# First input projection of a two-block transformer: another order of its units and steps

## The chip, the cores and the metric

The kernel runs as one program on 1 core of one Trainium2 chip. The metric is the device time of one execution in microseconds. Before the change three runs gave 1263.35, 1260.20 and 1263.27 us, median 1263.27.

## What is computed

x has 256 tokens of 1024 features. The first block is applied once, then the second block in two layers (l = 0, 1). All is float32. The first block, cut to what matters:

```python
h = rms_norm(x, norm_mix_g)
qa, ka, va, qc, kc, vc, rx, rgate, gates = split(h @ w_in)        # 1024 x 8192
ya = moba_attention(qa, ka, va)             # 8 heads of 64, causal, ALiBi (one block of 256)
xr = causal_dwconv(rx, rg_conv_w, rg_conv_b)                      # 4 taps
r, i = sigmoid(xr @ w_a + b_a), sigmoid(xr @ w_x + b_x)           # 16 blocks of 64
a = exp(-8 * r * softplus(-rg_lambda))
b = sqrt(1 - a**2) * i * xr
yb = scan(h_t = a_t * h_(t-1) + b_t) * gelu(rgate)
yc = rms_norm(diff_attention(qc, kc, vc, lam)) * (1 - lam_init)   # 4 heads, two softmaxes each
g = sigmoid(gates + b_gate)                                       # three branches
x = x + (g0 * (ya @ w_a) + g1 * (yb @ w_b) + g2 * (yc @ w_c)) @ w_out
x = x + (gelu(u_gate) * u_val) @ ffn_down       # u = 3-tap conv of rms_norm(x) @ ffn_up
```

A layer of the second block has a projection into a pool mixer, an attention over a window of 128 with sinks and partial rope, a gated 3-tap convolution and gates, then a merge, an output projection and an FFN, with layer norms. Its rope needs tables of sine and cosine of the positions, computed once.

## The kernel before

Activations lie as tiles of 128 features by 256 tokens. Weights come as **units**: one unit is the weight tile (128 output features, up to 8 blocks of 128 inputs), 512 KB. A unit passes SP (a DMA into one of three raw buffers), ACT (a copy rounded to the short format, whi), DVE (the rest, wlo = raw - whi) and PE (three products for each of 8 blocks, 24 matmuls: whi by xhi, whi by xlo, wlo by xhi). Its result lies in one of three PSUM banks, and ACT copies it out (the "eviction"); tiles of rx get their convolution taps by DVE there.

The stages follow each other: win1 (64 units), merge1 (16), wout1, up1, down1, and for each layer win2, wout2, up2, down2. All engines run their programs in order and meet by semaphores; no scheduler moves anything. `schedule()` is the table of what is woven into the units: `at(n, step)` puts a step behind unit n in the program of each engine that has a part in it. In one slot ACT does the eviction of unit n, `weights` steps, whi of unit n+3, then the other steps; DVE does the `weights` of slot n+1, wlo of unit n+3, then the other steps; the list `order` sorts steps within a slot (rg_split, rg_scan, turn_v, rope, values, weights, scores, then all others). PE does unit n and then its steps.

The steps: `turn_v` transposes v. `scores` has q by k on PE, scale, ALiBi and maximum on DVE (with a table that POOL scales for each head) and the exps on ACT, for two heads (or both maps of one difference head). `weights` divides on DVE, transposes on PE, and ACT copies the result to probT. `values` is the product with v. `rg_gates t` is, for tile t of xr, two products on PE, tanh on ACT and products on DVE; sigmoid is taken as tanh of the half. In before, the decay a is made by a reciprocal of 1 + tanh (`rg_recip`, L1580), the square roots of all eight tiles are one ACT instruction (`rg_roots`, L840), then for each tile `rg_input` (POOL), `rg_scan` (DVE, then the product with the gelu on POOL, L579) and `rg_split` (ACT and DVE, high and low part). `diff_stats` sums squares over a head by products with a matrix of ones (L1210), ACT takes roots and DVE one reciprocal of 128x1024 (L1559). The units of win1 are q, k, v of both attentions (0 to 23), rx (24 to 31), rgate (32 to 39) and the 24 gates (40 to 63); attention steps stand at slots 12 to 37, the difference norm at 38 and 39, rg_gates at 40 to 47, the scan at 50 to 59.

## Time and profile before

| | us |
|---|---|
| runs, median | 1263.27 |
| the profiled execution, its own time | 1262.84 |
| its span (first to last instruction) | 1261.0 |
| PE busy | 1217.1 |
| DVE busy | 861.9 |
| ACT busy | 704.8 |
| POOL busy | 400.3 |
| mean granted clock of TensorE | 0.984 |

The span begins with the program's first instruction; the time of the execution is 1.8 us longer. Matmuls overlap, so that a busy PE is not yet PE at its peak. A row of the timeline gives the start, the time from the first start to the last end of the merged instructions, and in brackets the idle time before them and what ended it. In the span, win1's matmuls run from 15 to 255 us, merge1 begins at 255.4, and the projections of the second block begin near 540 and 900 us.

### The profile page before, as it was taken

The numbers are of one execution on the slowest core, as the hardware profiler recorded it, in microseconds if no ns is written. First come the engines' busy times: TensorE is split into PE (matmuls) and PEld (weight loads), VectorE is DVE, ScalarE is ACT, GpSimd is POOL, SyncE is SP. The second block draws the span as 40 slices with busy tenths as digits, with TensorE's granted clock in tenths as the row PEclk, the third lists the DMA queues.
The fourth block names the chain that finished last, engine by engine and source line by source line (L and its number), as shares of the span: only waits on it lengthen the run. The fifth ranks groups of instructions, "written<-read, shape, count | busy, mean of one in ns | idle before, by whom it ended". The sixth has DMA issues, their size and how long they took to land. (4 is left out here: it accounts for less than half of the span.)

```text
span 1261.0 us, 27167 instructions
## 1 busy us (share of the span) xinstructions
PE 1217.1 (97%) x10208; PEld 1191.2 (94%) x10208; DVE 861.9 (68%) x1457; ACT 704.8 (56%) x1221; POOL 400.3 (32%) x376
## 2 busy tenths in 40 slices
PE   8999979799999999999999999999999999999997
PEld 8998879799999999998999999999998999999997
DVE  6667677577777754677577777755767677777755
ACT  4665557445666654566545666644466545666642
POOL 3021001723234411130146534413620338443313
PEclk9998989999999999999999999999999999999999
DMA  7643434366466666444664566665454654566662
GB/s 268 186 134 119 149 101 147 121 200 192 146 198 189 193 188 188 160 152 135 184 201 134 162 189 197 186 193 176 136 165 136 186 182 133 185 185 192 190 186 83
DMA packets 60288, 212.70 MB, mean 169 GB/s; under 512 B 6688, under 2 KB 7968, under 8 KB 60064
## 3 DMA queue, kind: packets, MB, share of 16 engines
q1 hardware_dynamic: 60192, 211.39, 54.7%
q8 instruction: 65, 1.06, 0.4%
q14 instruction: 31, 0.25, 0.1%
HBM read 210.31 MB, written 1.05 MB: 168 GB/s over the span
## 5 line engine op out<-in xcount | busy, mean ns | idle before, releaser
L1350 DVE TENSOR_TENSOR wlo<-raw,whi 128x1024 fp32r<-128x1024 f32 (+1 forms) x400 | 490.1, 1226 | 291.0 <-ACT whi L702 288.0
L1026 PE MATMUL bank<-xhi,whi 128*128 128x256 f32 x2240 | 637.2, 284 | 13.4 <-DVE wlo L1350 11.9
L1027 PE MATMUL bank<-xlo,whi 128*128 128x256 f32 x2240 | 624.6, 279 | 0.0
L1028 PE MATMUL bank<-xhi,wlo 128*128 128x256 f32 x2240 | 624.6, 279 | 0.0
L702 ACT ACTIVATE whi<-raw 128x1024 fp32r<-128x1024 f32 (+1 forms) x400 | 415.5, 1040 | 153.9 <-PE bank L1028 144.0
L1026 PEld LDWEIGHTS bank<-xhi,whi 128*128 128x128 f32 x2240 | 424.2, 189 | 23.8 <-DVE wlo L1350 16.3
L1028 PEld LDWEIGHTS bank<-xhi,wlo 128*128 128x128 f32 x2240 | 425.2, 190 | 0.0
L1027 PEld LDWEIGHTS bank<-xlo,whi 128*128 128x128 f32 x2240 | 424.3, 189 | 0.6
L603 POOL TENSOR_TENSOR fprod<-ugate,uval 128x256 f32<-128x256 f32 x66 | 95.6, 1449 | 211.0 <-DVE uval L1697 205.4
L1026 PE MATMUL bank<-fhi,whi 128*128 128x256 f32 x528 | 148.8, 282 | 0.9 <-POOL flo L592 0.6
L1028 PE MATMUL bank<-fhi,wlo 128*128 128x256 f32 x528 | 148.2, 281 | 0.0
L1027 PE MATMUL bank<-flo,whi 128*128 128x256 f32 x528 | 148.2, 281 | 0.0
L617 POOL TENSOR_TENSOR u<-u,tmp 128x256 f32<-128x256 f32 x48 | 54.4, 1133 | 218.2 <-DVE tmp L1652 216.2
L1026 PE MATMUL bank<-yhi,whi 128*128 128x256 f32 x384 | 107.1, 279 | 0.2
L1028 PE MATMUL bank<-yhi,wlo 128*128 128x256 f32 x384 | 106.5, 277 | 0.0
L1027 PE MATMUL bank<-ylo,whi 128*128 128x256 f32 x384 | 106.5, 277 | 0.0
L1028 PEld LDWEIGHTS bank<-fhi,wlo 128*128 128x128 f32 x528 | 101.2, 192 | 0.0
L1026 PEld LDWEIGHTS bank<-fhi,whi 128*128 128x128 f32 x528 | 99.1, 188 | 1.3 <-issue 0.8
L1027 PEld LDWEIGHTS bank<-flo,whi 128*128 128x128 f32 x528 | 99.1, 188 | 0.1
L954 ACT ACTIVATE fhi<-fprod 128x256 f32 (+1 forms) x66 | 27.6, 418 | 95.2 <-POOL fprod L603 95.2
L1026 PEld LDWEIGHTS bank<-yhi,whi 128*128 128x128 f32 x384 | 72.1, 188 | 0.6 <-DVE ylo L1641 0.6
L1028 PEld LDWEIGHTS bank<-yhi,wlo 128*128 128x128 f32 x384 | 72.5, 189 | 0.0
(198 smaller groups left out, 1296.4 us busy)
## 6 DMA issues: line engine op xcount, KB each, us to landing
raw<-in_w_win SPq DMA_DIRECT2D x140, 512.0 KB, 3.6
raw<-in_w_up SPq DMA_DIRECT2D x132, 512.0 KB, 3.6
raw<-in_w_down SPq DMA_DIRECT2D x48, 448.0 KB, 3.5
raw<-in_w_merge SPq DMA_DIRECT2D x32, 512.0 KB, 4.2
raw<-in_w_out SPq DMA_DIRECT2D x24, 512.0 KB, 3.6
raw<-in_w_down SPq DMA_DIRECT2D x24, 512.0 KB, 3.5
x<-in_x SPq DMA_DIRECT2D x4, 256.0 KB, 4.0
rgw<-in_rg_w SPq DMA_DIRECT2D x1, 1024.0 KB, 10.1
```

The source lines that it names most:

```text
L603: pool.tensor_tensor(tile(fprod, t % 3), tile(ugate, t % 3), tile(uval, t % 3), ALU.mult).then_inc(product, 1)
L617: ins = pool.tensor_tensor(m, m, branch_part(base, t, branch), ALU.add)
L702: act.activation(whi[:, n % RING, 0:blocks * P], raw[:, n % RING, 0:blocks * P], ACT.Copy).then_inc(split_hi, 1)
L954: act.activation(tile(fhi, t, it, 3), tile(fprod, t % 3), ACT.Copy).then_inc(f_hi, 1)
L1026: pe.matmul(ps, whi[:, slot, w], hi, start=first, stop=False)
L1027: pe.matmul(ps, whi[:, slot, w], lo, start=False, stop=False)
L1028: return pe.matmul(ps, wlo[:, slot, w], hi, start=False, stop=last)
L1350: dve.tensor_tensor(wlo[:, n % RING, w], raw[:, n % RING, w], whi[:, n % RING, w].bitcast(f32), ALU.subtract) \
```

## The change

The units of win1 are taken in another order (`PLAN1`): q/k tile, rx tile, alternating, for 16 units; then v and the difference heads' q, k, v; then rgate and gates. The recurrence's steps stand at slots 6 to 31, ahead of and between the attentions; its last product (now a step of its own, `rg_hidden`) and split at 42 to 50. A pair of heads is begun every three units instead of every two. The decay is an ACT exp, and the drive is made from it by two DVE products, with no reciprocal; the intermediate tiles lie where gates go later, and their evictions wait for that. `rg_gelu` moves from slot 48 to 41. The difference norm sums squares in single columns (`diff_sums`, 8 products of one column), with a root and a reciprocal of 128x8, diagonal matrices by POOL (`diff_recip`) and a product with ones for each head that spreads the inverse over the features (`diff_spread`). The rope tables are computed in down1 of the first block instead of slots 2 to 8. In win2 of both layers `weights` and `values` stand one unit later.

```diff
+PLAN1 = sum([[t, 24 + t] for t in range(KT)], []) + list(range(8, 24)) + list(range(32, WIN1))
...
-    phase("win1", "w_win1", WIN1, (8,))
+    start["win1"] = 0
+    units += [("w_win1", t, 0, 8) for t in PLAN1]
...
-    b = START["win1"]
+    for n, name in enumerate(("prepare_scalars", "prepare_exps", "prepare_series", "prepare_sum", "prepare_softplus")):
+        at(1 + n, name)
+    for t in range(KT):
+        at(6 + 2 * t, "rg_gates", t)
+    at(22, "rg_roots",)
+    for t in range(KT):
+        at(23 + t, "rg_input", t)
+        at(24 + t, "rg_scan", t)
+        at(42 + t, "rg_hidden", t)
+        at(43 + t, "rg_split", t)
     for half in range(NQT):
-        at(b + 12 + half, "turn_v", 0, half)
+        at(21 + half, "turn_v", 0, half)
+        at(33 + half, "turn_v", 1, half)
     for pair in range(MOBA_H // 2):
-        at(b + 13 + 2 * pair, "scores", pair)
+        at(23 + 3 * pair, "scores", pair)
         for i in range(2):
-            at(b + 15 + 2 * pair + i, "weights", 2 * pair + i)
-        at(b + 17 + 2 * pair, "values", 2 * pair)
-    for half in range(NQT):
-        at(b + 24 + half, "turn_v", 1, half)
-    for h, n in enumerate((25, 28, 31, 33)):
-        at(b + n, "scores", MOBA_H // 2 + h)
-        at(b + n + 3, "weights", MOBA_H + h)
-        at(b + n + 4, "values", MOBA_H + h)
-    for t in range(KT):
-        at(b + 40 + t, "rg_gates", t)
-    at(b + 38, "diff_stats",)
-    at(b + 39, "diff_norm",)
-    for t in range(KT):
-        at(b + 41 + t, "rg_recip", t)
-    at(b + 48, "rg_gelu",)
-    at(b + 49, "rg_roots",)
-    for t in range(KT):
-        at(b + 50 + t, "rg_input", t)
-        at(b + 51 + t, "rg_scan", t)
-        at(b + 52 + t, "rg_split", t)
+            at(25 + 3 * pair + i, "weights", 2 * pair + i)
+        at(27 + 3 * pair, "values", 2 * pair)
+    for h in range(DIFF_H):
+        at(35 + 3 * h, "scores", MOBA_H // 2 + h)
+        at(38 + 3 * h, "weights", MOBA_H + h)
+        at(39 + 3 * h, "values", MOBA_H + h)
+    at(41, "rg_gelu",)
+    at(49, "diff_sums",)
+    at(50, "diff_recip",)
+    for h in range(DIFF_H):
+        at(51 + 2 * h, "diff_spread", h)
+        at(52 + 2 * h, "diff_norm", h)
+        at(53 + 2 * h, "diff_low", h)
...
-                at(b + 11 + 4 * pair + i, "weights", w + i)
-            at(b + 13 + 4 * pair, "values", w)
+                at(b + 12 + 4 * pair + i, "weights", w + i)
+            at(b + 14 + 4 * pair, "values", w)
...
-    b = START["win1"]
-    for i, name in enumerate(("prepare_scalars", "prepare_turns", "prepare_angles", "prepare_sines", "prepare_series",
-                              "prepare_sum", "prepare_softplus", "prepare_cosines")):
-        at(b + 1 + i, name)
...
+        DECAY, ROOT = GATE1 + KT, GATE1 + 2 * KT
...
-                pool.wait_ge(rg_recip, t + 1)
                 pool.wait_ge(rg_in, t + 1)
                 pool.wait_ge(rg_root, 1)
-                xr = u1[:, XR + t, :]
-                link(pool.tensor_tensor(xr, xr, u1[:, KC + t, :], ALU.mult))
-                link(pool.tensor_tensor(xr, xr, u1[:, VA + t, :], ALU.mult))
-                pool.tensor_scalar(u1[:, QA + t, :], u1[:, KC + t, :], 2.0, -1.0, ALU.mult, ALU.add).then_inc(rg_driven, 1)
-
-            def step_rg_scan(t):
+                xr, decay = u1[:, XR + t, :], u1[:, DECAY + t, :]
+                link(pool.tensor_tensor(xr, xr, u1[:, ROOT + t, :], ALU.mult))
+                pool.tensor_scalar(decay, decay, -1.0, 1.0, ALU.mult, ALU.add).then_inc(rg_driven, 1)
+
+            def step_diff_recip():
+                pool.wait_ge(diff_inverse, 1)
+                for h in range(DIFF_H):
+                    for half in range(NQT):
+                        ins = pool.tensor_scalar(u1[:, VC + h, half * P:half * P + P], ident, stats[:, 2 * h + half:2 * h + half + 1], None,
+                                                 ALU.mult)
+                    ins.then_inc(diff_diag, 1)
+
+            def step_rg_hidden(t):
                 pool.wait_ge(rg_state, t + 1)
                 pool.wait_ge(rg_gelu, 1)
-                pool.tensor_tensor(u1[:, XR + t, :], u1[:, VA + t, :], u1[:, RGATE + t, :], ALU.mult).then_inc(rg_hidden, 1)
-
-            STEPS = {"scores": step_scores, "pool_sums": step_pool_sums, "rg_input": step_rg_input, "rg_scan": step_rg_scan}
+                pool.tensor_tensor(u1[:, XR + t, :], u1[:, ROOT + t, :], u1[:, RGATE + t, :], ALU.mult).then_inc(rg_hidden, 1)
...
+            def step_prepare_exps():
+
+                act.wait_ge(prep, 2)
+                act.activation(small[:, SP2:SP2 + KT], small[:, SP2:SP2 + KT], ACT.Exp, scale=-1.0).then_inc(lam_exp, 1)
+                act.activation(small[:, LAMS + 2:LAMS + 4], small[:, LAMS:LAMS + 2], ACT.Exp).then_inc(lam_exp, 1)
...
+            def step_diff_sums():
                 act.wait_ge(diff_sum, 1)
-                act.activation(u1[:, VC + 2:VC + 4, :].rearrange("p a s -> p (a s)"), ps_out[:], ACT.Sqrt, scale=1.0 / P,
-                               bias=eps_col(RMS_EPS)).then_inc(diff_root, 1)
-
-            def step_diff_norm():
-                for h in range(DIFF_H):
-                    act.wait_ge(diff_y, h + 1)
-                    act.activation(yhi[:, 12 + h, :], u1[:, QC + h, :], ACT.Copy).then_inc(diff_hi, 1)
...
+                if t == 0:
+                    act.wait_ge(soft_ready, 1)
+                act.wait_ge(rg_tanh, 3 * t + 1)
+                act.activation(u1[:, ROOT + t, :], tmp[:, t % 2, :], ACT.Tanh, scale=small[:, SP2 + t:SP2 + t + 1],
                                bias=small[:, SP2 + t:SP2 + t + 1]).then_inc(rg_tanh, 1)
+                act.activation(u1[:, DECAY + t, :], tmp[:, t % 2, :], ACT.Exp, scale=small[:, SPN + t:SPN + t + 1],
+                               bias=small[:, SPN + t:SPN + t + 1]).then_inc(rg_tanh, 1)
...
-                act.wait_ge(copied, 4 * KT)
+                act.wait_ge(copied, COPIED1[39])
                 act.activation(u1[:, RGATE:RGATE + KT, :], u1[:, RGATE:RGATE + KT, :], ACT.Gelu_apprx_tanh).then_inc(rg_gelu, 1)
 
             def step_rg_roots():
-                act.wait_ge(rg_tanh, 2 * KT)
-
-                act.wait_ge(diff_lo, DIFF_H)
-                act.activation(u1[:, VA:VA + KT, :], u1[:, QA:QA + KT, :], ACT.Sqrt).then_inc(rg_root, 1)
+                act.wait_ge(rg_in, KT)
+                act.activation(u1[:, ROOT:ROOT + KT, :], u1[:, ROOT:ROOT + KT, :], ACT.Sqrt, scale=0.25).then_inc(rg_root, 1)
...
+                    if DECAY <= place < ROOT:
+                        act.wait_ge(rg_state, place - DECAY + 1)
+                    elif place >= ROOT:
+                        act.wait_ge(rg_hidden, place - ROOT + 1)
+                    act.activation(u1[:, place, :], ps, ACT.Tanh, scale=0.5,
+                                   bias=small[:, HBG + place - GATE1:HBG + place - GATE1 + 1]).then_inc(copied, 1)
...
+                    if name == "down1" and i == 3 and isinstance(it, int):
+                        step_prepare_sines()
+                        load_sqrt()
...
+            def step_diff_sums():
                 pe.wait_ge(diff_sq, DIFF_H)
-                pe.wait_ge(out_read, 8)
                 for h in range(DIFF_H):
-                    ps = (ps_misc, ps_out)[h // 2][:, (h % 2) * S:(h % 2) * S + S]
-                    mm = pe.matmul(ps, ones[:], u1[:, KC + h, :], start=True, stop=True, skip_group_check=True)
-                    if h == 1:
-                        mm.then_inc(misc_done, 1)
+                    for half in range(NQT):
+                        mm = pe.matmul(ps_turn[:, 2 * h + half:2 * h + half + 1], u1[:, KC + h, half * P:half * P + P], ones[:, 0:1],
+                                       start=True, stop=True, skip_group_check=True)
                 mm.then_inc(diff_sum, 1)
+
+            def step_diff_spread(h):
+                pe.wait_ge(diff_diag, h + 1)
+                pe.matmul(diff_bank(h)[:, 0:S], ones[:], u1[:, VC + h, :], start=True, stop=True).then_inc(diff_spread, 1)
...
+                link(dve.tensor_scalar(small[:, SPN:SPN + KT], small[:, SP2:SP2 + KT], -2.0, None, ALU.mult))
...
+            def step_diff_norm(h):
+                dve.wait_ge(diff_spread, h + 1)
+                o = u1[:, QC + h, :]
+                dve.scalar_tensor_tensor(o, o, small[:, G08:G08 + 1], diff_bank(h)[:, 0:S], ALU.mult, ALU.mult).then_inc(diff_y, 1)
+
+            def step_diff_low(h):
+                dve.wait_ge(diff_hi, h + 1)
+                low(ylo[:, 12 + h, :], u1[:, QC + h, :], yhi[:, 12 + h, :], diff_lo)
 
             def step_rg_gates(t):
                 dve.wait_ge(misc_read, MISC[("rg_gates", t)] + 1)
-                xr = u1[:, XR + t, :]
-
-                dve.scalar_tensor_tensor(xr, tmp[:, 2 + t % 2, :], 1.0, xr, ALU.add, ALU.mult).then_inc(rg_in, 1)
-
-
-            def step_rg_recip(t):
-                dve.wait_ge(rg_tanh, 2 * t + 2)
-                rec = u1[:, KC + t, :]
-                link(dve.tensor_scalar(rec, u1[:, QA + t, :], 1.0, None, ALU.add))
-                dve.reciprocal(rec, rec).then_inc(rg_recip, 1)
+                xr, decay = u1[:, XR + t, :], u1[:, DECAY + t, :]
+                dve.scalar_tensor_tensor(xr, tmp[:, 2 + t % 2, :], 1.0, xr, ALU.add, ALU.mult).then_inc(rg_mixed, 1)
+                dve.wait_ge(rg_mixed, t + 1)
+                dve.wait_ge(rg_tanh, 3 * t + 3)
+                link(dve.scalar_tensor_tensor(xr, decay, 1.0, xr, ALU.add, ALU.mult))
+                dve.scalar_tensor_tensor(decay, decay, 1.0, u1[:, ROOT + t, :], ALU.add, ALU.mult).then_inc(rg_in, 1)
...
-                dve.tensor_tensor_scan(u1[:, VA + t, :], u1[:, QA + t, :], u1[:, XR + t, :], 0.0, ALU.mult, ALU.add).then_inc(rg_state, 1)
+                dve.tensor_tensor_scan(u1[:, ROOT + t, :], u1[:, DECAY + t, :], u1[:, XR + t, :], 0.0, ALU.mult, ALU.add).then_inc(rg_state, 1)
...
+                    if name == "down1" and isinstance(it, int):
+                        if i == 1:
+                            step_prepare_turns()
+                        elif i == 2:
+                            step_prepare_angles()
+                        elif i == 4:
+                            step_prepare_cosines()
```

The order in which ACT meets the Gelu (before: units 47 to 49; `ACT_TABLE_LOAD` switches the set of functions, L888 is the eviction of a gate tile, L702 is whi, L834 the Gelu, L840 the roots):

```order
L826 ACTIVATE tmp<-bank,small 128x256
L827 ACTIVATE tmp<-bank,small 128x256
L829 ACTIVATE u<-tmp,small 128x256
L888 ACTIVATE u<-bank,small 128x256
L702 ACTIVATE whi<-raw 128x1024
L834 ACT_TABLE_LOAD
L834 ACTIVATE u<-u 128x2048
L888 ACTIVATE u<-bank,small 128x256
L702 ACTIVATE whi<-raw 128x1024
L840 ACT_TABLE_LOAD
L840 ACTIVATE u<-u 128x2048
L888 ACT_TABLE_LOAD
```

and in the change (units 41 to 44; L798 is the exps of scores, L849 the Gelu, L906 the eviction of a gate tile, L716 whi, L818 and L819 values of a difference head, L857 rg_split, L810 probT):

```order
L798 ACTIVATE prob,small<-prob,small 128x256
L849 ACT_TABLE_LOAD
L849 ACTIVATE u<-u 128x2048
L906 ACTIVATE u<-bank,small 128x256
L716 ACTIVATE whi<-raw 128x1024
L818 ACTIVATE u<-bank 128x256
L819 ACTIVATE u<-bank 128x256
L906 ACTIVATE u<-bank,small 128x256
L716 ACTIVATE whi<-raw 128x1024
L857 ACTIVATE yhi<-u 128x256
L906 ACTIVATE u<-bank,small 128x256
L810 ACTIVATE probT<-bank 128x384
```

The Gelu stands behind the exps of a difference head instead of behind a tile of gates.

DVE at units 41 to 43 of before (L1350 is wlo, L1573 rg_gates, L1579 and L1580 rg_recip):

```order
L1350 TENSOR_TENSOR wlo<-raw,whi 128x1024
L1573 SCALAR_TENSOR_TENSOR u<-tmp,u 128x256
L1579 TENSOR_SCALAR u<-u 128x256
L1580 RECIPROCAL u<-u 128x256
L1350 TENSOR_TENSOR wlo<-raw,whi 128x1024
L1573 SCALAR_TENSOR_TENSOR u<-tmp,u 128x256
L1579 TENSOR_SCALAR u<-u 128x256
L1580 RECIPROCAL u<-u 128x256
L1350 TENSOR_TENSOR wlo<-raw,whi 128x1024
L1573 SCALAR_TENSOR_TENSOR u<-tmp,u 128x256
L1579 TENSOR_SCALAR u<-u 128x256
L1580 RECIPROCAL u<-u 128x256
```

and in the change (units 41 to 44; L1545 ends the scores, L1372 is wlo, L1558 to L1569 are the weights of a difference head, L1376 a low part):

```order
L1545 TENSOR_SCALAR small<-small 128x2
L1372 TENSOR_TENSOR wlo<-raw,whi 128x1024
L1558 RECIPROCAL small<-small 128x2 x2
L1564 TENSOR_SCALAR small<-small 128x2
L1566 TENSOR_SCALAR prob<-prob,small 128x128
L1569 SCALAR_TENSOR_TENSOR prob<-prob,small 128x128
L1566 TENSOR_SCALAR prob<-prob,small 128x256
L1569 SCALAR_TENSOR_TENSOR prob<-prob,small 128x256
L1372 TENSOR_TENSOR wlo<-raw,whi 128x1024
L1376 TENSOR_TENSOR ylo<-u,yhi 128x256
L1372 TENSOR_TENSOR wlo<-raw,whi 128x1024
L1376 TENSOR_TENSOR ylo<-u,yhi 128x256
```

The weights of the difference head stand directly behind one wlo.

DVE in win2 of layer 0, before (behind the scores of the third pair; L1611 to L1614 gated_conv, L1354 low parts, L1533 to L1542 weights):

```order
L1611 TENSOR_SCALAR u<-zpad,vec 128x256
L1613 SCALAR_TENSOR_TENSOR u<-zpad,vec,u 128x256 x2
L1614 TENSOR_TENSOR u<-u 128x256
L1354 TENSOR_TENSOR ylo<-u,yhi 128x256
L1533 TENSOR_TENSOR small<-small 128x2
L1534 RECIPROCAL small<-small 128x2
L1542 TENSOR_SCALAR prob<-prob,small 128x128
L1542 TENSOR_SCALAR prob<-prob,small 128x256
L1350 TENSOR_TENSOR wlo<-raw,whi 128x1024
```

and in the change (L1631 to L1634, L1376, L1557 to L1566; L1372 is wlo):

```order
L1631 TENSOR_SCALAR u<-zpad,vec 128x256
L1633 SCALAR_TENSOR_TENSOR u<-zpad,vec,u 128x256 x2
L1634 TENSOR_TENSOR u<-u 128x256
L1376 TENSOR_TENSOR ylo<-u,yhi 128x256
L1372 TENSOR_TENSOR wlo<-raw,whi 128x1024
L1376 TENSOR_TENSOR ylo<-bank,yhi 128x256
L1557 TENSOR_TENSOR small<-small 128x2
L1558 RECIPROCAL small<-small 128x2
L1566 TENSOR_SCALAR prob<-prob,small 128x128
L1566 TENSOR_SCALAR prob<-prob,small 128x256
L1372 TENSOR_TENSOR wlo<-raw,whi 128x1024
```

One wlo and the low part of values have come in between.

## Rows read from the trace of the kernel before

**Rows 1.** The page: engine totals, and TensorE's granted clock in 40 slices, in tenths.
```profile
PE 1217.1 (97%) x10208; PEld 1191.2 (94%) x10208; DVE 861.9 (68%) x1457; ACT 704.8 (56%) x1221; POOL 400.3 (32%) x376
...
PEclk9998989999999999999999999999999999999999
```

**Rows 2.** Waits of PE, 18 to 256 us: total, times, longest.
```profile
PE bank L1026 <- DVE wlo L1350: 9.7, 7, 2.4
PE bank L1222 <- ACT tmp L827: 6.6, 1, 6.6
PE bank L1178 <- DVE prob L1545: 4.4, 2, 2.9
```

**Rows 3.** Stretches: length, PE busy (instructions), PEclk, DMA share, GB/s.
```profile
18.40:53.80 35.40, 35.40 (x300) 1.00 0.62 188
...
114.40:121.30 6.90, 6.90 (x36) 0.57 0.48 152
...
129.00:134.90 5.90, 5.83 (x36) 0.71 0.49 130
...
214.40:230.00 15.60, 15.54 (x120) 0.89 0.54 169
```

**Rows 4.** Timeline of PE: start, length, line, idle time before and its releaser.
```profile
72.13 0.55 PE L1178 MATMUL bank<-const,prob 128*128 128x128 f32 x3
...
76.31 0.49 PE L1178 MATMUL bank<-const,prob 128*128 128x128 f32 x3
...
114.37 0.90 PE L1178 MATMUL bank<-const,prob 128*128 128x128 f32 x3 [2.92 <-DVE prob L1545]
...
121.28 0.81 PE L1198 MATMUL bank<-probT,u 128*128 128x256 f32 x4
```

**Rows 5.** Groups by line and shape, 18 to 257 us: busy us, mean ns, idle.
```profile
L829 ACT ACTIVATE u<-tmp,small 128x256 f32<-128x256 f32 x8 | 4.8, 604 | 0.0
...
L1725 DVE SCALAR_TENSOR_TENSOR u<-bank,vec,u 128x255 f32<-128x255 f32 x8 | 3.8, 480 | 6.8 <-ACT u L883 6.8
...
L1559 DVE RECIPROCAL u<-u 128x1024 f32<-128x1024 f32 x1 | 6.6, 6552 | 1.4 <-ACT u L813 1.4
...
L545 POOL TENSOR_SCALAR table<-const 128x384 f32<-128x384 f32 x16 | 19.3, 1213 | 97.1 <-DVE small L1521 96.8
...
L574 POOL TENSOR_SCALAR u<-u 128x256 f32<-128x256 f32 x8 | 3.2, 406 | 0.7
```

**Rows 6.** Timeline of ACT, a pair's exps, and the Gelu with its table.
```profile
60.65 0.40 ACT L782 ACTIVATE prob<-prob,small 128x128 f32<-128x128 f32 x1 [1.56 <-DVE small L1521]
...
62.42 0.37 ACT L886 ACTIVATE u<-bank 128x256 f32<-128x256 f32 x1
...
201.58 1.05 ACT L702 ACTIVATE whi<-raw 128x1024 fp32r<-128x1024 f32 x1
202.65 1.28 ACT L834 ACT_TABLE_LOAD   x1
203.94 1.92 ACT L834 ACTIVATE u<-u 128x2048 f32<-128x2048 f32 x1
```

**Rows 7.** Timeline of DVE, weights of a difference head, then wlo.
```profile
126.90 0.36 DVE L1534 RECIPROCAL small<-small 128x2 f32<-128x2 f32 x2
...
128.94 1.22 DVE L1350 TENSOR_TENSOR wlo<-raw,whi 128x1024 fp32r<-128x1024 f32 x1
```

**Rows 8.** Waits of PE, 548 to 613 us; timeline of DVE before 581.65.
```profile
PE bank L1178 <- DVE prob L1542: 3.0, 3, 1.4
...
579.41 0.42 DVE L1614 TENSOR_TENSOR u<-u 128x256 f32<-128x256 f32 x1
...
581.05 0.55 DVE L1542 TENSOR_SCALAR prob<-prob,small 128x128 f32<-128x128 f32 x2
```

**Rows 9.** Timeline of PE: sums of one column, and diff_stats.
```profile
9.13 0.58 PE L1083 MATMUL bank<-ones,dev 128*128 128x1 f32 x4
...
155.15 1.89 PE L1210 MATMUL bank<-u,ones 128*128 128x256 f32 x8
```

94 lines of the change are left out of this document (42 added, 52 removed).

## The prediction

> **What bounds the kernel now.** I read the page first: PE 97% busy, and a granted clock that is below full in the early slices [rows 1]. An engine that is always busy leaves only two things to win: stretches in which it waits, and stretches in which it runs at the lower of its two clocks (2.4 and 1.2 GHz). So next came the waits of PE over the first input projection (18 to 256 us), where the reader is to see that three causes make up 20.7 us: 9.7 for low parts of weights, 6.6 for one tile of the gates, 4.4 for attention weights [rows 2]. Then the stretches behind these waits: in an undisturbed stretch 300 matmuls take 35.4 us (0.118 each, 2.83 for a unit of 24) at clock 1.00; behind the waits the clock is 0.57 (in two stretches, of 6.9 and 6.4 us), 0.71 (5.9) and 0.89 (15.6) [rows 3], where one of the two at 0.57 stands for both. Length times missing clock is 3.0 + 2.8 + 1.7 + 1.7 = 9.2 us. Directly: transposes, scores and a unit take 4.18 us at full clock (72.13 to 76.31) and 6.91 behind the wait that ends at 114.37 (to 121.28) [rows 4], which is 2.7 where the product said 3.0. I scale by that and take 8.4 us. Elsewhere PE hardly waits, but for 3.0 us in the second block's projection [rows 8]; layer 1 repeats the pattern, and I take it as equal: 6 us for both.
>
> **Why it waits there.** Everything queues in order. ACT writes whi of unit n+3 behind unit n's eviction, DVE subtracts wlo behind that, and PE needs wlo when it starts unit n+3. What stands in front of either delays PE, once it is more than about two units (5.7 us) late. In before that happens at the reciprocal over four tiles of the difference norm (6.55 us) [rows 5], at the weights of a difference head behind the taps of the convolution (2.04 us of DVE, 126.90 to 128.94) [rows 7], and in the closed loop POOL, DVE, POOL, ACT, DVE of the scan.
>
> **Part 1, the recurrence first.** Units alternate between q/k tiles and rx tiles; rg_gates stands at every second unit from 6 to 20. For two units and one rg_gates DVE has two wlo at 1.22 [rows 7], three taps at 0.48 [rows 5] and three products as wide, 5.3 us; ACT two whi at 1.05 [rows 6], two evictions and two tanh of about 0.5, the tanh of 0.60 [rows 5] and the exp, which I put at the same 0.60 since its operands are the same (bounds 0.40, the exp of half the width in rows 6, and twice that), 5.3 us. PE has 5.67 plus 0.8 of gates (two products of the shape of which four take 1.5 in rows 9; bounds 0.7 and 1.0). Both fit under 6.5 us. DVE waits in each rg_gates for ACT's exp; whi and wlo of unit n+3 stand ahead of it, so only what follows is late, and my count leaves 1.1 us or more before each unit. The prepare steps of units 1 to 5 stand beside taps now; there too the count leaves 1.1 us, since the rope tables have gone. The reciprocals vanish from DVE, the scan is between attention steps and its product (rg_hidden) comes 18 units later: no closed loop. So the 9.7 and 6.6 us go, and with the taps gone from the difference heads the 4.4 too: -20.7, and -8.4 for the clock.
>
> **Part 2, what comes late instead.** Three places, each counted from the end of the unit named.
> (a) Units 22 and 23, ACT: v's transpose, a table load (1.28), the roots (1.92) [rows 6] (the lengths are those of the Gelu of the same width), a second load and the exps of scores (1.77, 60.65 to 62.42). From the end of unit 22: roots until 5.0, eviction and whi of 26 until 6.3, the load beside DVE's wlo until 7.5, DVE's logits until 9.1, the exps until 10.15. PE wants weights 0 at 9.9 and weights 1 at 13.2; DVE has them at 10.05 and 14.0, the latter behind wlo of 27 and the first scan. 0.2 + 0.8 = 1.0 us.
> (b) Unit 41, ACT: eviction, probT, whi of 44 (until 1.9); DVE's wlo until 3.0, its logits until 4.7; the exps end at 5.7; then the gelu, 1.28 + 1.92 less overlap, until 8.85. Only now come the eviction of 42 and whi of 45 (until 10.2), DVE's wlo of 45 (11.35) and, behind it, weights 10 with 2.0 us [rows 7]: ready at 13.3. PE is there at 10.25: 1.35 for transposes and scores (4.18 less a unit), 0.6 for values (0.81 with its tail), three units of 2.83 [rows 4]. A wait of 3.05 us, and by the stretch of rows 4, where the same transposes, scores and unit stood behind a wait of 2.92, 2.7 us of slow clock: 5.8.
> (c) Unit 49: diff_sums (1.8), then ACT's root between two loads, unit 50, whi and wlo of 53, rg_split's low part, the reciprocal of 128x8 (7.8), POOL's diagonals. POOL shows no such operation; the nearest rows are a product with scalars over 128x256 at 0.41 and the tables of 128x384 at 1.21 [rows 5], so two diagonals lie between 0.4 and 2.4, and I take 0.7, by the nearer size: 8.6 against PE's arrival at 7.3. A wait of 1.3 us (bounds 1.0 and 3.0). The wait of 1.5 (4.4 less 2.9) [rows 2] had a slow stretch behind it, shorter ones in the scan hardly (rival 2 has the rows), so I add nothing.
> Sum of the three: 8.1 us.
>
> The Trainium skill (ScalarE: Activation LUTs, section "What ACT_TABLE_LOAD costs") says that each switch of the set costs a drain of about 1.38 us beside the load. The trace disagrees: the load starts 0.02 us after the whi before it has ended, and the Gelu 0.01 us after the load [rows 6]. By the rule (a) would grow by two drains and (b) by one, some 4 us in all, and the time would be 1244; that lies inside rival 2.
>
> **Part 3, PE's own work.** diff_stats (8 records, 1.9 us with the tail under which the next unit starts, 1.5 in place [rows 9]) goes. diff_sums has 16 records of one column, at 0.11 each by the spacing of the same shape (0.44 for four) [rows 9]: 1.8. Four spreads have the shape of the four products that went, but stand apart, each with a tail of its own: 1.6. +1.9 us, all on PE's path.
>
> **Part 4, weights one unit later in the second block.** In before the wait (581.65) stands behind gated_conv, whose last product ends at 579.83, and its low part; the scaling of the weights ends at 581.60 [rows 8], 8.7 us after unit 17. In the new order DVE has the wlo of 21 (whose whi stands behind gated_conv's copy on ACT, until 8.7) and a values low part ahead of weights 4: wlo until 9.9, low part 10.2, weights 11.1 us after unit 17, with PE there at 10.6. So 0.5 us of each of the four large waits stays, 2.0 of 6. -3.8 us (bounds 0 and -6).
>
> **Part 5, rope tables in down1.** ACT has two loads at 1.28 [rows 6] and two sines of 0.60 at most, 3.8 us, at the fourth unit; DVE ten products of 0.48 at most in two units and two more later. PE's slack is two units (some 5.3 us) less the 2.3 of whi and wlo, so 3.0 us, and what ACT is late beyond that it can make up while PE runs two units. Nothing, up to +1. The three-unit stride of the first attentions adds no PE work; DVE's work for three units there is about 9.4 us (three wlo, logits, weights, low part, three scans) against 11 of PE (8.5 and the 2.5 that two units of the old stride show beside theirs).
>
> **Sum.** 1262.84 - 20.7 - 8.4 + 8.1 + 1.9 - 3.8 = 1239.9; I say 1240. The profiled execution lies 0.4 us under the median of the three runs (1263.27), so it is taken as it stands. About 0.3% (3.8 us) is what a measurement of this kernel tells from no change.
>
> **Rivals.**
> 1. None of the new waits happens: PE is never late in either place, the clock stays full. 1262.84 - 29.1 + 1.9 - 6 = 1229.6. For it: my three places all hang on 1 to 3 us at the end of a long count, and in before nothing in rows 2 lies in the first attentions, whose stride was shorter. Against: the gelu's 3.1 us on ACT stand in the order between exps and whi, whatever else moves. Chance 0.18.
> 2. More waits of the same kind. The margins of 1.1 us in units 3 to 12 are used up, or each wait of 1.3 us costs the clock 1.7 us as the one before 129.07 did [rows 3], and (b) throws units 45 to 47 late. Three more such events at 1.3 + 1.7 and 1.7 for (c): +10.7, so 1250.6. For it: waits here have come with a slow stretch in four cases. Against: the last six waits of the scan, 1.2 us on average [rows 2], left the slice from 221 to 252 us at nine tenths or more [rows 1]. Chance 0.22.
> 3. Slower: the recurrence closes a loop among PE, ACT and DVE over eight rounds, because ACT may not begin rg_gates t before DVE has ended t-2 (tmp has two buffers), and DVE waits for the exp. If everything were serial, a round would be ACT 2.0, DVE 1.5, PE 0.8 and the 5.3 of the other DVE work, 9.6 us instead of 6.5: 25 us for eight rounds, and with the slow clock of such waits (2.7 each) 46: 1286. It decides from a round of about 9.4 us on. Against: whi and wlo stand ahead of the waiting instruction. Chance 0.03.
> 4. No change: the waits move and come back in the same size (within 3.8 us); needs 23 us more than I found. Chance 0.04.
> The forecast, 1235 to 1246 by itself, has 0.53.
>
> **Numbers.** Faster 0.93, same 0.04, slower 0.03. The range reaches to rival 1 and to rival 2: 1230 to 1250 holds the forecast and about half of each, 0.8.
>
> **What would show it.** Right: PE's waits for wlo in 18 to 235 us fall from 9.7 to under 2; no wait behind the first rg_gates; one wait of about 3 us for attention weights right behind the Gelu (near 170 us) with a clock near 0.6 after it; merge1 begins near 236 instead of 255; four waits near 0.5 in the second block. Wrong: no wait behind the Gelu (rival 1); many waits in the first 60 us (rival 3), or a clock under 0.9 over whole slices (rival 2). No other stage should change its length by over 1 us.

## The result, and the profile after

The changed kernel takes 1254.47 us (median of five runs, 1248.09 to 1257.82) against 1263.27: a ratio of 0.9926, 95% interval [0.9902, 0.9949]. In a second job it was 0.9919 [0.9904, 0.9933]. So it is faster by 0.7 to 0.8%, and 14.5 us slower than the forecast of 1240. The profiled execution is the fastest of the five: 1248.09 us, span 1246.3, which is 14.75 us below that of before. All single numbers below come from this one and its counterpart, if no other run is named; they can explain 8 us of the miss, and not the 6.4 us from this execution to the median.

The page after; its rows answer to [rows 1]. PE has the same share, and the low digits of the clock at the front are one fewer.

```profile
PE 1220.6 (98%) x10224; PEld 1196.0 (96%) x10224; DVE 851.9 (68%) x1458; ACT 709.0 (57%) x1229; POOL 400.8 (32%) x376
...
PEclk9999989999999999999999999999999999999999
```

Waits of PE from 14 to 240 us, the counterpart of [rows 2] (total, times, longest):

```profile
PE bank L1200 <- DVE prob L1569: 3.9, 1, 3.9
PE bank L1200 <- DVE prob L1566: 2.5, 3, 1.4
PE bank L1235 <- POOL u L585: 1.7, 1, 1.7
PE bank L1048 <- POOL xlo L650: 1.1, 1, 1.1
```

The 9.7 us for wlo, the 6.6 for the gates' tile and the old 4.4 for attention weights are gone. What came instead stands at the three places (a), (b), (c) of the forecast. The projection (first matmul to the first of merge1) fell from 240.44 to 224.21 us: -16.2, forecast -19.1.

Place (b), behind the Gelu. First PE, which answers to [rows 4], then ACT and DVE, which lead up to it (start, length, idle time in brackets):

```profile
174.39 0.90 PE L1200 MATMUL bank<-const,prob 128*128 128x128 f32 x3 [3.86 <-DVE prob L1569]
175.22 1.66 PE L1189 MATMUL bank<-u 64*128 64x128 f32 x8
176.80 0.58 PE L1048 MATMUL bank<-xhi,whi 128*128 128x256 f32 x1
177.18 0.41 PE L1049 MATMUL bank<-xlo,whi 128*128 128x256 f32 x1
...
181.62 0.81 PE L1220 MATMUL bank<-probT,u 128*128 128x256 f32 x4
```

```profile
165.82 0.19 ACT L798 ACTIVATION_READ_ACCUMULATOR prob<-prob,small 128x1 f32 x1
166.03 1.28 ACT L849 ACT_TABLE_LOAD   x1
167.32 1.92 ACT L849 ACTIVATE u<-u 128x2048 f32<-128x2048 f32 x1
169.15 0.46 ACT L906 ACTIVATE u<-bank,small 128x256 f32<-128x256 f32 x1
169.50 1.05 ACT L716 ACTIVATE whi<-raw 128x1024 fp32r<-128x1024 f32 x1
```

```profile
170.59 1.32 DVE L1372 TENSOR_TENSOR wlo<-raw,whi 128x1024 fp32r<-128x1024 f32 x1 [5.64 <-ACT whi L716]
...
173.85 0.48 DVE L1569 SCALAR_TENSOR_TENSOR prob<-prob,small 128x256 f32<-128x256 f32 x1
```

Read from below: PE gets the weights at 174.39, because DVE scales them behind a wlo that it can begin at 170.59, because ACT wrote its whi at 169.50, behind table load and Gelu. From 174.39 to 181.62 transposes, scores and a unit take 7.23 us at a mean granted clock of 0.54, where 4.18 is the full-speed length [rows 4].

So far the forecast is short by 3 us. The other 5 are in the stages behind, which do the same work as before. Take three pairs of merge units and the nine gate units between and behind them in the second block's first layer, 360 matmuls of one form, first in before and then in after:

```profile
612.93:653.73 40.80, 40.80 (x362) 1.00 0.62 194
```

```profile
596.32:638.72 42.40, 42.40 (x363) 1.00 0.61 186
```

PE waits for nothing, the granted clock is 1.00 in both, and yet 1.6 us more pass: 40.80/360 = 113.3 ns from one start to the next, 42.40/360 = 117.8. Nearly all projection matmuls of all profiles have one of these two distances (here: the **pitch**), and a stretch of them without an interruption (no distance over 120 ns) has the same one throughout. Of the distances that are one or the other, 3612 of 9112 were slow (117.8) in before (40%) and 5588 of 9183 after (61%). 1976 more at 4.5 ns are 8.9 us.

### The profile page after: what moved, and what is told of

Read it like the earlier page. It is cut to its first block and busy times, and to the rows that moved or that the text cites. A ratio compares the mean times of both kernels' runs of the same rounds, so it can differ in the third digit from the quotient of the medians.

```text
span 1246.3 us, 27229 instructions
## 1 busy us (share of the span) xinstructions
PE 1220.6 (98%) x10224; PEld 1196.0 (96%) x10224; DVE 851.9 (68%) x1458; ACT 709.0 (57%) x1229; POOL 400.8 (32%) x376
## 3 DMA queue, kind: packets, MB, share of 16 engines
HBM read 210.31 MB, written 1.05 MB: 170 GB/s over the span
## 5 line engine op out<-in xcount | busy, mean ns | idle before, releaser
L1372 DVE TENSOR_TENSOR wlo<-raw,whi 128x1024 fp32r<-128x1024 f32 (+1 forms) x400 | 493.6, 1235 | 307.7 <-ACT whi L716 304.7
L716 ACT ACTIVATE whi<-raw 128x1024 fp32r<-128x1024 f32 (+1 forms) x400 | 415.7, 1040 | 153.3 <-PE bank L1050 144.2
```

The costliest lines, as they stand in the source:

```text
L716: act.activation(whi[:, n % RING, 0:blocks * P], raw[:, n % RING, 0:blocks * P], ACT.Copy).then_inc(split_hi, 1)
L1372: dve.tensor_tensor(wlo[:, n % RING, w], raw[:, n % RING, w], whi[:, n % RING, w].bitcast(f32), ALU.subtract) \
```

## The experiments

Theory at the outset: the waits behave as forecast, and the rest of the gain went into the pitch. Rivals: the pitch follows from what DVE, ACT and the DMAs do beside it; or the profile's differences are chance. Every ratio is to runs of the kernel before on the same chip; the medians of before were 1261 to 1266 us.

### Both kernels again

No edit. 

> The changed kernel, not edited, in a second job. Theory A: the 8 to 9 us that the change lost against its forecast are in the pitch of the projection matmuls (128x128 by 128x256), which holds one of two values for a whole unbroken stretch of them, 113.3 or 117.8 ns, and is drawn when a stretch begins. The first profile of this kernel has 5518 of 9091 at the slower one (61%). If the draw hangs on the order of instructions alone, the same stretches have the same pitch again, and the span is 1246 within 2 us. If it hangs on small differences of timing too, as the five times from 1248 to 1258 suggest, the share of slow ones lies elsewhere between 45 and 90%, and the span moves by 4.5 us for each 1000 of them. Rival B, the pitch is set by what DVE, ACT and the DMAs do beside it: the same stages have the same pitch, whatever the start of the stretch was. Median time expected by either: 1248 to 1258.

> The kernel before, not edited, profiled once more. Its first profile has about 39% of the matmuls at the slow pitch. Theory A (drawn at each start, with some chance in it): the share is another one, 30 to 60%, and the span moves from 1261 by 4.5 us for each 1000 matmuls more or fewer. Rival B: the same stages slow, span within 1 us of 1261. A third reading, that all differences between profiles are noise of the chip: no relation between span and share.

| | median us | ratio | span | slow share |
|---|---|---|---|---|
| before, first profile | 1263.27 | | 1261.0 | 40% |
| before again | 1262.08 | 1.0004 [0.9993, 1.0014] | 1257.5 | 41% |
| after, first profile | 1254.47 | 0.9926 | 1246.3 | 61% |
| after again | 1251.99 | 0.9919 [0.9904, 0.9933] | 1249.6 | 68% |

The share belongs to the kernel more than to the run. Many stretches have the same pitch in both profiles of a kernel; others differ (the first output projection and up1 together have 518 slow of 1248 in one and 1169 in the other, and are 149.92 and 152.75 us long). So both readings of theory A hold in part. Against rival B there is so far only that the neighbours are no slower: DVE's wlo takes 1.22 us beside either pitch, ACT's whi 1.05. The runs below decide it, since they add nothing but products on PE.

One more thing differs between the two profiles of before: its first projection takes 240.44 us at a mean granted clock of 0.95 in the first and 237.52 at 0.97 in the second. So some 3 us of what the changed kernel wins there depend on which execution was profiled.

### One step ahead of the long stretches

A stretch has its pitch from its first matmuls on. So what stands in the interruption ahead of it may set it (theory A). The edit, at the starts of the long stretches (18 by count, though the expectations say 17):

```diff
+            def settle(ps):
+                for _ in range(1):
+                    pe.transpose(ps, ident, ident)          # or: pe.matmul(ps, ones[:], ones[:], start=True, stop=True)
...
                 begin(n, result, it, per, rper)
+                if fresh:
+                    settle(bank_of(result)[:, S:S + P])
```

> The changed kernel with one transposition of the identity (128x128, its result never read) put ahead of 17 long unbroken stretches of projection matmuls: the third unit of each output projection and each up projection, the first unit behind each loop of an up projection, the first and the nineteenth unit of each down projection, unit 58 of the first input projection, and unit 25 of the two later input projections. In the two profiles so far all 26 stretches that begin behind three transpositions alone run at 113.3 ns, whichever pitch the stretch before had, while those behind other steps take either. Theory A: the long stretches then all run at 113.3; of 5518 slow matmuls some 4500 go, 4500 x 4.5 ns = 20 us, less 17 x 0.27 = 4.6 us for the transpositions: 15 us faster than the changed kernel, span about 1231. If one transposition is not enough and merely draws anew, half the stretches are slow: span 1240 to 1250. Rival B (the pitch is set by the other engines): the stretches keep their pitch, and the kernel is 4.6 us slower than the changed one, span 1251.

> As the run with one transposition, with a plain 128x128 product of ones (fp32) at the same 17 places in its stead. It tells whether a transposition sets the pitch or any break does. Theory A: the pitch is drawn anew or flipped at each of the 17 places, so that stretches that were slow become fast and the other way round, and about half of the long ones are slow: span 1240 to 1252. If any instruction between two streams sets the fast pitch: as the transposition, about 1231. Rival B: the same pitches as in the changed kernel, 17 x 0.3 = 5 us slower, span 1251.

With the transposition: 1249.91 us, ratio 0.9901 [0.9886, 0.9916], share 67%. My expectation of 1231 failed: behind the one transposition 6 of 13 stretches were fast. With the product at the same places: 1247.77, 0.9883 [0.9867, 0.9899], share 54%, and 12 of 13 such stretches fast. That the pitch changed at all where PE alone had got an instruction speaks against rival B, which expected the same pitches. The long stretches that stayed slow began elsewhere: behind a layer norm shift, a pause, a values step.

So the product went to these places too (24 by count), and then, at 23 of them, in a width of 256 columns:

```diff
-    pe.matmul(ps, ones[:], ones[:], start=True, stop=True)
+    pe.matmul(ps, ones[:], cst("alibi", S), start=True, stop=True)    # ps 256 columns wide
```

> The changed kernel with single 128x128 products (fp32, result never read) ahead of 27 stretches: as in the run with 17 such products, where 12 of the 13 stretches that began behind one alone ran at 113.3 ns, and now also where the long slow stretches of that run began: behind the 256 column product of each layer norm shift, at unit 5 of each up projection, at unit 27 of the later input projections (in place of 25), at unit 2 of the first. Theory A2 (the pitch is set by the last instruction ahead of a stretch and how it ends: behind a single short product fast, behind a 256 column fp32 product flipped): of the 4912 slow matmuls of that run some 3000 become fast, 13.5 us off, less 8 x 0.28 us for the products: span 1236, median 1237. Rival A3 (each start draws at random, and 12 of 13 was luck): half of them slow, span 1245 to 1250. Rival B (other engines set it): 1250.

> As the changed kernel with 24 single products of 128x128, but each product 256 columns wide (ones by a constant tile), and 23 of them (none at unit 2). It tests the rule for the pitch: so far a stretch behind one 128 column product was fast 45 times in 50, and one behind a step that ends in a 256 column fp32 product (rg_gates) had the other pitch than the stretch before it 45 times in 45. Theory A2: behind the wide products the pitch flips more often than it is reset, so that about half of the long stretches are slow, share 45 to 65%, median 1248 to 1254. Rival, any single product resets it: share below 30%, median 1244 (23 products of about 0.4 us).

Narrow: 1242.48 us, ratio 0.9824 [0.9796, 0.9851], share 23%, which is 5 us short of the 1237 expected. Wide: 1254.36, 0.9940 [0.9919, 0.9961], share 53%. The start of down1 in both, narrow first (the matmuls behind it, too):

```profile
431.87 0.38 PE L1069 MATMUL bank<-ones 128*128 128x128 f32 x2
432.01 0.36 PE L1048 MATMUL bank<-fhi,whi 128*128 128x256 f32 x1
432.21 0.28 PE L1049 MATMUL bank<-flo,whi 128*128 128x256 f32 x1
```

```profile
436.25 0.59 PE L1069 MATMUL bank<-const,ones 128*128 128x256 f32 x2
436.49 0.47 PE L1048 MATMUL bank<-fhi,whi 128*128 128x256 f32 x1
436.80 0.28 PE L1049 MATMUL bank<-flo,whi 128*128 128x256 f32 x1
```

The second matmul of the stretch starts 0.20 us behind the first in one, 0.31 in the other; then the stretch runs at 113.3 or 117.8 ns. That first distance goes with the width of the product and does not tell the pitch: it is 0.20 us in the few slow stretches behind a narrow product, too. All profiles together, stretches behind one kind of step alone:

```
one 128-column product          76 of  81 fast, from either pitch before
three transpositions           209 of 216 fast, from either pitch before
values of a difference head     56 of  56 fast
one transposition                6 of  13 fast
the added 256-column product    15 of  16 slow
rg_gates, two 256-column ones  112 of 112 the other pitch than the stretch before
values of a pair of heads      114 of 123 the other pitch than the stretch before
transposes and pool_mix         21 of  22 slow
rope, one 256-column product    61 of 150 fast
diff_spread, norm shift, one    12 of  78 fast
```

The row of rg_gates is why the win1 of after alternates: eight rounds, eight flips. The rule is empirical, and the last two rows show that it is not complete: rope is a single wide product like the one that was added, and either pitch follows it. Two wide products flip, one wide one gives slow in 170 of 244 cases (the added ones and the last two rows), and a layer norm shift with a wide product behind it gave fast 4 times of 4; I have no mechanism that gives all of this.

### The two kernels at the same pitch

The 24 products in the kernel before (units 2 and 48 of win1, 26 of win2, the rest the same). 

> The kernel before with the single 128x128 products put ahead of the same stretches as in the changed kernel with 24 of them (that run was announced with 27; by count there are 24, and 18 in the earlier ones announced with 17). It compares the two kernels at nearly the same pitch: in the changed kernel the products brought the share of slow matmuls from 61 or 68% to 23% and the median from 1252.0 and 1254.5 to 1242.5. Theory: the change is worth its forecast 20 to 23 us less the 4 us of waits that came out longer, 17 to 19 us, once the pitch is alike; the kernel before has only 40% slow, so the products win it 9456 x 0.2 x 4.5 ns = 8 us and cost 24 x 0.28 = 7 us: median 1260 to 1263, and the difference to the changed kernel with products 18 to 20 us. Rival: the change itself makes the later stages slower, whatever the pitch: the difference stays at 9 to 11 us, median 1252.

1259.33 us, ratio 0.9965 [0.9946, 0.9985], share 19%. The changed kernel with the products had 0.9824 and 23%, so at nearly equal pitch the change is worth 1.41%, 17.8 us (by the two intervals some 4 us more or less), where as delivered it is worth 0.7 to 0.8%. The theory said 18 to 20, and the rival, that the change slows the later stages whatever the pitch, 9 to 11.

### Which part of the change costs the pitch

One part alone in the kernel before, and the same part undone in the changed one:

```diff
-                at(b + 11 + 4 * pair + i, "weights", w + i)
-            at(b + 13 + 4 * pair, "values", w)
+                at(b + 12 + 4 * pair + i, "weights", w + i)
+            at(b + 14 + 4 * pair, "values", w)
```

> The kernel before with one part of the change alone: weights and values of the later input projections one unit later (b+12+4p+i, b+14+4p). The forecast gave this part -3.8 us. In the first profile of the changed kernel the two projections have 1.7 us of these waits left of 5.8. Theory: the waits fall by 4.1 us, and the two projections together take 194.6 - 4.1 = 190.5 us at the same pitches; but these steps draw the pitch anew, and the stretches of 48 matmuls between them and all behind may change: median 1257 to 1260. Rival: the waits fall and come back elsewhere in the same stage (for values, behind ACT): median 1261 to 1263.

> The changed kernel with one part of the change undone: weights and values of the later input projections back at b+11+4p+i and b+13+4p. It is the counterpart of the run that makes this part alone in the kernel before, where the waits fell, all 8 merges and the output projection behind each of the later input projections went from 113.3 to 117.8 ns, the share of slow matmuls rose from 40 to 60% and the time by 2 us. Theory (these steps stand last ahead of the long stretches, and so set their pitch): merges and output projections are fast again, 5.44 and 8.16 us apiece in place of 5.65 and 8.48, the share falls from 61 to 68% to 40 to 50%, some 1800 matmuls x 4.5 ns = 8 us come back, the waits of the two stages rise from 1.7 to 5.8 us, together 3 to 4 us faster than the changed kernel: median 1248 to 1251. Rival (the slow pitch in this kernel comes from the other parts of the change): the share stays above 55%, and the kernel is 4 us slower than the changed one: 1256 to 1258.

Alone: 1264.80 us, ratio 1.0020 [1.0002, 1.0039], above both expectations, though PE's waits in these stages fall as they should (one row for the layer, as in after). Share 60%. Undone: 1247.84, ratio 0.9893 [0.9872, 0.9914], with the waits back, and so no slower than the change whole (0.9926 and 0.9919); that it is faster is likely, but the intervals overlap (the others begin at 0.9902 and 0.9904). Share 50%. The same 360 matmuls, alone and undone:

```profile
610.49:652.88 42.39, 42.39 (x362) 1.00 0.62 186
```

```profile
596.76:637.56 40.80, 40.80 (x362) 1.00 0.63 195
```

The pitch of the 46 units of this stage (its 38 and, woven into the last 17, the 8 of the merge) and the 8 of the output projection behind it, in four kernels (F fast, S slow):

```
before       SFFSFSSFSSFFFFFFFFFFFFFFFSFFFFFFFFFFFFFFFFFFFFFFSSSSSS
part alone   FFFSFSSSFFFFFFFSSFSFFFFSSSFSSSSSSSSSSSSSSSSSSSSSFSSSSS
after        FFFSFSFSFFFFFFFSSFSFFFFSSSFSSSSSSSSSSSSSSSSSSSSSFSSSSS
part undone  FFFSFSSFFFFFFFFFFFFFFFFFFSFFFFFFFFFFFFFFFFFFFFFFSSSSSS
```

This settles it for this part: with it, the 21 units from the 28th on, all merge units and the first two of the output projection among them, are slow in whichever kernel; without it they are fast. Both layers do this. Together the two stages have 310 slow matmuls in before, 1471 in after, 1442 with the part alone and 297 with it undone.

The step that stands last ahead of these units is the same in all four kernels, the last values step. What differs is the pitch ahead of it. PE in before, then in after (units left out between the rows):

```profile
599.75 0.49 PE L1178 MATMUL bank<-const,prob 128*128 128x128 f32 x3
600.08 1.03 PE L1231 MATMUL bank<-u,poolw 128*128 128x256 f32 x4
603.86 0.87 PE L1198 MATMUL bank<-probT,u 128*64 128x256 f32 x8
```

```profile
586.60 0.49 PE L1200 MATMUL bank<-const,prob 128*128 128x128 f32 x3
589.76 0.87 PE L1220 MATMUL bank<-probT,u 128*64 128x256 f32 x8
```

In before pool_mix (L1231) stands behind the last transposes and leaves a slow unit; the values flip it to fast. In after the last transposes come one unit behind pool_mix and leave a fast unit; the values flip it to slow. Both fit the counts above.

The other large block, merge1 and its output projection, does not follow this part: of their 576 matmuls 575 distances are slow in after and with the part undone, none in before and with the part alone. It comes with the changes in win1, and no run tells with which of them.

### The waits themselves

The Gelu behind the root of the difference norm, and then two more steps one unit later:

```diff
-        at(42 + t, "rg_hidden", t)
-        at(43 + t, "rg_split", t)
-    at(41, "rg_gelu",)
+        at(51 + t, "rg_hidden", t)
+        at(52 + t, "rg_split", t)
+    at(50, "rg_gelu",)
```

> The changed kernel with one step moved: the GELU of the gates from slot 41 (ahead of the last two exps) to slot 50, behind the Sqrt of the difference norm, with rg_hidden at slots 51 to 58 and rg_split at 52 to 59 in place of 42 to 49 and 43 to 50. It tests the forecast's term (b). Theory: PE's wait of 3.86 us for the weights at 174.39 goes, and so does the stretch of slow clock behind it (7.23 us for the 37 instructions from 174.39 instead of about 4.2): 6 to 7 us off, and one table load less on ACT; the first input projection ends near 232.5 in place of 239.1. Rival: the wait only moves, because DVE is behind there in any case (its 1.7 us lows of those units), and PE waits 2 to 4 us at a later weights step or for wlo: under 2 us gained. The share of slow matmuls is drawn anew at each step (60 to 70% so far in this kernel), which moves the whole by up to 3 us either way. Median expected: theory 1245 to 1248, rival 1250 to 1252.

> As the run with the GELU at slot 50, and two more steps put one unit later: diff_spread, diff_norm and diff_low at slots 52+2h, 53+2h and 54+2h (they were one earlier), and the weights and values steps of the later input projections at b+13+4p+i and b+15+4p (b+12 and b+14). It tests the forecast's term (c), 1.69 us for POOL's diagonals, and the 2.0 us that it leaves of the waits in the later projections (1.7 in the first profile: 0.56 + 0.30 and 0.57 + 0.30). Theory: 3.4 us less than with the GELU alone, median 1242 to 1245. Rival, that these waits hang on DVE's order and not on the slot: the same four waits of the later projections stay, 1.7 us less only.

Gelu moved: 1244.10 us, ratio 0.9835 [0.9808, 0.9862]; win1 takes 217.57 us in place of 223.45 and 224.21. The wait and its slow clock are gone; same transposes as at 174.39 above:

```profile
171.16 0.55 PE L1200 MATMUL bank<-const,prob 128*128 128x128 f32 x3
171.64 0.93 PE L1189 MATMUL bank<-u 64*128 64x128 f32 x8
```

All three: 1244.37, ratio 0.9822 [0.9788, 0.9856]. The wait (c) goes too (win1 215.08), but in the later projections the wait for DVE turns into one for ACT, and their first 29 units take 0.7 to 0.8 us longer (97.28 and 97.24 us against 96.44 and 96.53). So by the traces only the first of the two further steps pays; the times of the two runs can't tell them apart. Waits of PE in the first of these stages:

```profile
PE bank L1220 <- ACT probT L810: 2.1, 3, 1.0
```

Both kinds of edits together, and then the attention one unit later against the recurrence, in place of the shift in the later projections:

> The three edits of the waits (GELU at slot 50, diff_spread one unit later, weights and values of the later projections one unit later) together with the products of the run with 27 of them (the last unit of the first projection that gets one is 59 and not 58, that of the later ones 28 and not 27). If both theories hold and their gains add: 1254.5 - 9.5 - 11 to 15 = 1229 to 1234. If only the waits count: 1244. If only the pitch counts: 1237.

> The changed kernel with the whole attention of the first input projection one unit later against the recurrence (turn_v at 22 and 34, scores from 24 and 36, weights from 26 and 39, values from 28 and 40, diff_sums at 50, diff_recip at 51, diff_spread, diff_norm and diff_low at 53+2h, 54+2h and 55+2h), the GELU at 51, rg_hidden at 52 to 59 and rg_split at 53 to 60, and the 24 products. The later input projections are those of the changed kernel. It tests the forecast's term (a): PE waits 2.5 us in three weights steps at 99 to 116 us, which I put down to the roots and two table loads ahead of the first exps. Theory: with one unit more between rg_roots and the first scores 1.5 to 2.5 of these go, and with the waits (b) and (c) gone too the median is 1233 to 1235, under the 1235.9 of the run with both kinds of edits. Rival: these waits hang on DVE's load in these units (scan, scores and weights of a pair together), and stay: 1236 to 1237.

Together: 1235.90 us, ratio 0.9774 [0.9747, 0.9800], 2 us above the expected 1229 to 1234. With the attention later: 1233.79, ratio 0.9783 [0.9761, 0.9806]. The two can't be told apart by their ratios, and both beat before by about 2.2% and the changed kernel by 1.4 to 1.5%. The win1 of the second takes 213.91 us (230.54 less 16.63), with 2.0 us of waits for weights in three, where 2.5 stood: so (a) hardly falls, and my reading of it (roots and loads ahead of the exps) is not confirmed; the wlo, logits and scan that DVE has in one unit there remain as the likelier cause, not shown.

```profile
PE bank L1207 <- DVE prob L1577: 2.0, 3, 0.9
PE bank L1048 <- POOL xlo L650: 1.1, 1, 1.1
```

## Why the prediction was wrong

**The waits that go** (-20.7 and -8.4 for their clock): right for the waits. None of them is in the profile after, and no round of rg_gates holds PE up. The clock went with them, but its size hangs on the execution: the mean granted clock of win1 was 0.95 and 0.97 in the two profiles of before. ACT's exp, taken at 0.60 us, took 0.600, and the roots 1.91. The diagonals on POOL, taken at 0.35 each between 0.2 and 1.2, took 0.60 each for the two that PE waited for (0.72 is the mean of all eight, of which one took 1.57); that is (c)'s error. The rows that answer to [rows 5 and 6], from the groups of 14 to 240 us:

```profile
L585 POOL TENSOR_SCALAR u<-const,stats 128x128 f32<-128x128 f32 x8 | 5.6, 722 | 21.6 <-DVE stats L1582 21.6
...
L844 ACT ACTIVATE u<-tmp,small 128x256 f32<-128x256 f32 x8 | 4.8, 600 | 0.0
...
L853 ACT ACTIVATE u<-u 128x2048 f32<-128x2048 f32 x1 | 1.9, 1913 | 0.0
...
L1229 PE MATMUL bank<-ones,u 128*128 128x1 f32 x16 | 1.8, 245 | 0.0
```

**The new waits** (+8.1): right in place and cause for (b) and (c), too small in sum. (a) 2.5 us for 1.0; (b) 3.86 and 3.05 of slow clock (7.23 less 4.18) for 3.05 and 2.7; (c) 1.69 for 1.3. Together 11.1. Moving the Gelu won 6 to 7 us in win1, which is (b). The cause of (a) is open (the run with the attention later). Two sums of the prediction are off by 0.2 us and don't matter: PE's arrival in (b) adds up to 10.44 and not 10.25, and 6 less 2.0 in the second block is 4.0 and not 3.8.

**PE's own work** (+1.9): diff_sums took the 1.8 us that was forecast; the spreads were not measured apart.

**Weights in the second block** (-3.8): the waits fell by 4.0, from 5.7 (3.0 and 2.7) to 1.7, with the 0.5 us that the forecast left of each measured as 0.6 and 0.3. One layer's waits, the counterpart of [rows 8]:

```profile
PE bank L1200 <- DVE prob L1566: 0.9, 2, 0.6
```

But alone the part brings nothing (ratio 1.0020), because more matmuls are slow.

**The rope tables in down1** (0, up to +1): right; down1 went from 67.70 to 65.97 us, PE waits 0.2 us in it, and the fall is its pitch (527 slow before, 134 after).

**The step that failed** is the last sentence, that no other stage would change its length by over 1 us, and with it the one duration of a unit, 2.83 us, that I took from the slow pitch [rows 3] as if a matmul of this form had one length. In the terms of its sum: the pitch was put at nothing, without a reason, and measured 8.9 us for 1976 more slow matmuls, 1765 of them behind win1. merge1 with no slow matmul before and all 384 slow after went from 43.52 to 45.23; up2 of layer 0 from 19 slow to 870, 122.66 to 125.86. Against the forecast's 22.9 the profile shows 14.75, 8.1 less: +3.0 for the waits of win1, +8.9 for the pitch, -0.2 for the second block, -1.7 for one stretch of lower clock fewer outside win1 (two of 3.4 us, three before) leave -1.9 not accounted for. So the count of slow matmuls gives the size of the miss only within some 2 us. The forecast was of the median, 1254.47, and the 6.4 us from the profiled execution to it have no trace of their own; whether they are pitch, too, is not shown. The changed kernel's other profile (1251.40 us) has 671 more slow matmuls, 3.0 us, in a span that is 3.3 us longer.

The Trainium skill (ScalarE: Activation LUTs, section "What ACT_TABLE_LOAD costs") has a drain of about 1.38 us with each load. The trace after disagrees as that of before did: the load starts 0.02 us behind the exps' last instruction, and the Gelu 0.01 us behind the load (rows of ACT above).

## What to carry to other kernels

Before a term of a sum is trusted, measure the spacing of the main instruction in several stages of the same profile: where it has two values at the same granted clock, a change of order can cost or win several per mille in stages that it doesn't touch (here 8.9 us of 1254). When a change has won its waits and not its time, divide the length of an untouched stretch by its count in both traces. And a single long step on the engine that feeds the weights (here a Gelu of 1.92 us and its table) belongs behind the last step that another engine waits for, not between two of them.

## What the runs showed of the hardware

- At a granted clock of 1.00, matmuls of 128x128 by 128x256 in the short format, each with its own weight load, start every 113.3 or every 117.8 ns. The first distances of a stretch show which it will be: fast ones settle over some four matmuls (120, 117, 116, 114, 113 ns), slow ones stay (118, 117, 118); behind one narrow product it shows at the fourth distance only (fast 202, 117, 117, 123, 118, 113, slow 201, 118, 117, 118, 118, 117). In the fifteen profiles none of 1615 runs of 15 or more matmuls changed its pitch. All changes stand at an interruption: another instruction, a wait, or a single longer distance, from 122 ns up, of which some are at the edges of loops and what makes the others is open.
- What stands last ahead of a stretch decides it, alone or with the pitch before, for the steps counted above, and not behind rope. 24 products of 128 columns, each with its results unread, made the changed kernel faster by 1% (0.9824 against 0.9919 and 0.9926).
- The Trainium skill (TensorE: Matmul & The Clock Gate, section "Back-to-back issue gap") says that in a stream of weight loads and matmuls the spacing is set by both. It gives 262 cycles, 109 ns, for an isolated 256-column matmul; the stretches here run at 113.3 or 117.8 ns. That agrees with its first sentence as far as it goes: the two values don't follow from it, and no run here varied the weight load alone.
